# Decay matrix by ReLU and one mask multiply, gates and roots after a unit, x loaded earlier

## The diff under test

The causal mask leaves the exponent. Per decay matrix ScalarE computes relu(gcum - operand), exponentiates with scale -1 and VectorE multiplies all sixteen by the upper triangle. This and the exponentials of `eg` and `kdx` now come in ScalarE's program behind the taps of unit 3, ahead of the SiLUs. TensorE forms gates and roots after unit 1 instead of within it, the bias row within unit 2. GpSimd takes the roots of keys and queries in one operation (128x32) instead of two (128x16), and forms beta times the values right after it. SyncE issues x, the identity and the small table ahead of the third weight unit. A first ScalarE activation that used no data of the kernel is gone.

```diff
@@ -280,7 +280,7 @@
         M.kT = cout1[:, 0:1024].rearrange("p (j s) -> p j s", j=4)
         M.kq = cout1[:, 1024:3072].rearrange("p (j c w n) -> p j c w n", j=4, c=2, w=2)
         M.kd = tm[:, 0, 0:512]
-        M.triu, M.nstrict, M.ones, M.near, M.same, delta, M.cap = (tab[:, i, :] for i in range(7))
+        M.triu, M.nstrict, M.ones, M.near, M.same, delta, _ = (tab[:, i, :] for i in range(7))
         M.delta = delta[:, 0:BASE]
         M.ab = M.dU[:, 0:2, :].rearrange("p a n -> p (a n)")
         M.sa, M.eb = (gs[:, i:i + 16].rearrange("p (c h) -> p c h", c=2) for i in (0, 16))
@@ -442,7 +442,7 @@
                     w, a = ((0, 0), (0, 1), (1, 0))[n]
                     m = e.matmul(bank[b][:, c * S:c * S + S], W[w][:, h, k * 256 + c * 128:k * 256 + c * 128 + 128],
                                  H[a][:, k, :], start=n_ == 0, stop=n_ == len(order) - 1, skip_group_check=True)
-                    if mid and n_ == 35:
+                    if mid and n_ == 23:
                         mid()
                 m.then_inc(q.sem, q.tick(tile, ("unit", i)))
                 drain(b, by, name)
@@ -638,11 +638,6 @@
                     m.then_inc(q.sem, q.tick(("tm", w, c)))
                     drain(b, AC, ("sq" if w < 2 else "tm", w, c))
 
-            def roots_and_gates():
-                roots()
-                gates()
-                bias_row()
-
             def queries_and_keys():
                 token_major(0)
                 token_major(1)
@@ -651,9 +646,12 @@
             for u in range(6):
                 at_unit = pieced_unit if u < 4 else b_unit
                 at_unit(("conv", u), DV, ("cin", u),
-                        mid=(None, roots_and_gates, None, None, None, queries_and_keys)[u])
+                        mid=bias_row if u == 2 else queries_and_keys if u == 5 else None)
                 if u == 0:
                     gates_unit()
+                elif u == 1:
+                    gates()
+                    roots()
                 elif u == 3:
                     b = take("sums")
                     opened(b)
@@ -670,7 +668,7 @@
                             m = e.matmul(bank[b][:, i * 128:i * 128 + 128],
                                          M.graw[:, s:s + 1].broadcast_to([128, 128]), M.triu, start=True, stop=True)
                         m.then_inc(q.sem, q.tick(("decay", g)))
-                        drain(b, DV, ("dU", g))
+                        drain(b, AC, ("drop", g))
 
             c_block("z", x_in, [(AC, ("zz", t)) for t in range(2)], lambda: token_major(2))
             b_unit(("qk", 0), DV, ("qk", 0), to=0)
@@ -1222,8 +1220,6 @@
                                  scale=par("pre_mix")[:, k:k + 1]).then_inc(q.sem, q.tick(("xh", "in", k)))
 
             e.dma_start(M.small[:, 0:8], A["small"][:, 0:8]).then_inc(LD["pre"], 16)
-            q.wait_ge(PO, "half")
-            e.activation(M.lg, M.half[:, 0:8], ACT.Copy).then_inc(q.sem, q.tick("table"))
             for p in range(4):
                 leading_of_tokens(2 * p, 2 * p + 1)
                 hi_piece(p, 4)
@@ -1260,7 +1256,8 @@
                             q.sem, q.tick(("sq", w, c)))
 
             for u in range(6):
-                next_unit()
+                if u != 4:
+                    next_unit()
                 if u == 5:
                     token_major(0)
                     token_major(1)
@@ -1273,8 +1270,6 @@
                     e.activation(M.ea, par("A_log"), ACT.Exp).then_inc(q.sem, q.tick("ea"))
                     q.wait_ge(q, "sn1")
                     e.activation(M.sn, M.sn, ACT.Ln, bias=1.0).then_inc(q.sem, q.tick("sn2"))
-                if u == 4:
-                    silu_of(3)
                 q.wait_ge(DV, ("cin", u))
                 q.wait_ge(PO, "pad")
                 for i in range(2):
@@ -1282,9 +1277,25 @@
                     e.activation(M.cout[:, a, :], M.cin[:, a, 0:S], ACT.Copy,
                                  scale=cw[:, a, 0:1]).then_inc(q.sem, q.tick(("tap", a, 0)))
                 if u == 3:
+                    q.wait_ge(DV, "gc")
+                    e.activation(M.eg, M.gcum, ACT.Exp).then_inc(q.sem, q.tick("eg"))
+                    q.wait_ge(DV, "kdx0")
+                    e.activation(M.kdx, M.kdx, ACT.Exp).then_inc(q.sem, q.tick("kdx"))
+                    next_unit()
+                    for g in range(4):
+                        b = at["decay", g]
+                        q.wait_ge(PE, ("decay", g))
+                        for i in range(4):
+                            s = 4 * g + i
+                            e.activation(M.dU[:, s, :], bank[b][:, i * 128:i * 128 + 128], ACT.Relu, scale=-1.0,
+                                         bias=M.gcum[:, s:s + 1]).then_inc(q.sem, q.tick(("drop", g)))
+                    q.wait_ge(q, ("drop", 3))
+                    e.activation(M.dU[:], M.dU[:], ACT.Exp, scale=-1.0).then_inc(q.sem, q.tick("dexp"))
                     silu_of(0)
                     silu_of(1)
+                elif u == 4:
                     silu_of(2)
+                    silu_of(3)
                 elif u == 5:
                     silu_of(4)
                     silu_of(5)
@@ -1301,14 +1312,7 @@
             for c in range(2):
                 q.wait_ge(PE, ("z", c))
                 q.wait_ge(PO, ("rstd", "in", c))
-                e.activation(M.zz[:, c, :], bank[at["z", c]][:], ACT.Silu, scale=M.ms[:, c:c + 1]).then_inc(
-                    q.sem, q.tick(("zz", c)))
-            q.wait_ge(DV, ("dU", 3))
-            e.activation(M.dU[:], M.dU[:], ACT.Exp).then_inc(q.sem, q.tick("dexp"))
-            q.wait_ge(DV, "gc")
-            e.activation(M.eg, M.gcum, ACT.Exp).then_inc(q.sem, q.tick("eg"))
-            q.wait_ge(DV, "kdx0")
-            e.activation(M.kdx, M.kdx, ACT.Exp).then_inc(q.sem, q.tick("kdx"))
+                e.activation(M.zz[:, c, :], bank[at["z", c]][:], ACT.Silu, scale=M.ms[:, c:c + 1]).then_inc(q.sem, q.tick(("zz", c)))
             next_unit()
             for c in range(2):
                 for w, dst in enumerate((M.kT[:, :, c * 128:c * 128 + 128], M.kq[:, :, c, 0, :], M.kq[:, :, c, 1, :])):
@@ -1784,13 +1788,9 @@
                     e.tensor_copy(M.gcum, bank[b][:, 0:16]).then_inc(q.sem, q.tick("gc"))
                     q.wait_ge(q, "gc")
                     tt(M.kdx, bank[b][:, 16:32], M.gcum, ALU.subtract, "kdx0")
-                    for g in range(4):
-                        b = at["decay", g]
-                        q.wait_ge(PE, ("decay", g))
-                        for i in range(4):
-                            s = 4 * g + i
-                            stt(M.dU[:, s, :], bank[b][:, i * 128:i * 128 + 128], M.gcum[:, s:s + 1], M.cap,
-                                ALU.subtract, ALU.min, ("dU", g))
+                elif u == 4:
+                    q.wait_ge(AC, "dexp")
+                    tt(M.dU[:], M.dU[:], rep(M.triu, 16), ALU.mult, "dU")
                 elif u == 5:
                     next_unit()
                     for c in range(2):
@@ -1802,7 +1802,7 @@
                     ts(rk, rk, EPS, None, ALU.add, None, "rn1")
 
             next_unit()
-            q.wait_ge(PO, "rk")
+            q.wait_ge(PO, "rn")
             for c in range(2):
                 q.wait_ge(AC, ("tm", 1, c))
                 tt(heads(M.tm[:, c, 512:1024]), heads(M.tm[:, c, 512:1024]), bc(rk[:, c, :], 64), ALU.mult, ("nk", c))
@@ -1810,7 +1810,6 @@
                 tt(heads(M.kb[:, c, :]), heads(M.tm[:, c, 512:1024]), bc(M.beta[:, 8 * c:8 * c + 8], 64), ALU.mult,
                    ("kb", c))
             next_unit()
-            q.wait_ge(PO, "rq")
             for c in range(2):
                 tt(heads(M.tm[:, c, 0:512]), heads(M.tm[:, c, 0:512]), bc(rq[:, c, :], 64), ALU.mult, ("nq", c))
 
@@ -1820,7 +1819,7 @@
                 tt(M.kTa[:, 2 * u:2 * u + 2, :], halves(bank[at["qk", u]][:]), rep(M.rbc, 2), ALU.mult, ("qk", u))
 
             keys(0)
-            q.wait_ge(AC, "dexp")
+            q.wait_ge(q, "dU")
             tt(M.AT, M.dU[:], rep(M.nstrict, 16), ALU.mult, "dS")
             next_unit()
             next_unit()
@@ -2288,21 +2287,18 @@
             load_T(0)
             load_T(1)
             q.wait_ge(DV, "rn1")
-            for w, name in ((1, "rk"), (0, "rq")):
-                o = M.rn.rearrange("p (c w h) -> p c w h", c=2, w=2)[:, :, w, :]
-                tt(o, o, M.half[:, 0:16].rearrange("p (c h) -> p c h", c=2), ALU.pow, name)
+            root(M.rn, "rn")
+            for c in range(2):
+                o = heads(M.tm[:, c, 1024:1536])
+                q.wait_ge(AC, ("tm", 2, c))
+                q.wait_ge(DV, "beta")
+                tt(o, o, bc(M.beta[:, 8 * c:8 * c + 8], 64), ALU.mult, ("vb", c))
             q.wait_ge(AC, ("kT", 1, 2))
             q.wait_ge(AC, "kdx")
             tt(heads(M.kd), heads(M.tm[:, 0, 512:1024]), bc(M.kdx[:, 0:8], 64), ALU.mult, "kd")
             q.wait_ge(DV, "ab_")
             for h in range(2, 8):
                 load_T(h)
```

(13 more changed lines are left out.)

## What the kernel has to compute

```python
qkv = causal_depthwise_conv_silu(qkv, conv_w)
q, k, v = jnp.split(qkv, 3, axis=-1)
q = l2_normalize(q.reshape(B, S, H, dh)) * (dh ** -0.5)
k = l2_normalize(k.reshape(B, S, H, dh))
beta = jax.nn.sigmoid(b)
g = -jnp.exp(A_log) * jax.nn.softplus(a + dt_bias)
g_cum = jnp.cumsum(to_chunks(g), axis=-1)
decay = jnp.exp(jnp.where(causal, g_cum[..., :, None] - g_cum[..., None, :], -jnp.inf))
k_beta = kc * bc[..., None]
m = jnp.where(strict, jnp.einsum('bhnid,bhnjd->bhnij', k_beta, kc) * decay, 0.0)
...
attn_intra = jnp.einsum('bhnid,bhnjd->bhnij', qc, kc) * decay
```

## Where the time went without the edit

| what | value |
|---|---|
| median of three runs | 912.32 us (911.5 to 912.76) |
| the profiled execution | 912.32 us, span 910.5 us |
| PE busy | 894.7 us (98%) |
| DVE busy | 603.6 us (66%) |
| ACT busy | 456.6 us (50%) |
| POOL busy | 91.7 us (10%) |
| 51 to 60 us | PE 9.00, DVE 7.20, ACT 7.91 us busy |
| 77 to 90 us | PE 13.00, DVE 13.00, ACT 5.19 us busy |

### Profiler output for the unedited kernel

How to read it: one execution, slowest core, us unless ns; L and a number is a source line. 1 busy time by engine, 2 the same in 40 slices (tenths; PEclk the granted TensorE clock), 3 DMA queues, 4 the chain that set the end, 5 groups by cost and what they waited for, 6 DMA issues and landing times.

```text
span 910.5 us, 12741 instructions
## 1 busy us (share of the span) xinstructions
PE 894.7 (98%) x5426; PEld 762.0 (84%) x5426; DVE 603.6 (66%) x723; ACT 456.6 (50%) x554; POOL 91.7 (10%) x94
## 2 busy tenths in 40 slices
PE   7999999999999999999999999999999999999997
PEld 7989888888888887888888878778788888888886
DVE  4989985776666557687867565555656666564665
ACT  5665554555444446645444255453355555454443
POOL 2022122100000000000125310110100000000000
PEclk9999999999999999999999999999999999999999
DMA  9644523244555554644565535454454356455531
GB/s 330 233 171 186 174 66 117 93 162 185 186 190 198 200 198 185 219 163 163 185 231 185 185 123 187 153 185 167 160 200 166 139 179 234 174 183 225 185 139 46
DMA packets 26089, 160.45 MB, mean 176 GB/s; under 512 B 3577, under 2 KB 4233, under 8 KB 8241
## 3 DMA queue, kind: packets, MB, share of 16 engines
q1 hardware_dynamic: 23616, 153.40, 46.0%
q0 software_dynamic: 2272, 6.24, 2.1%
q10 hardware_dynamic: 144, 0.00, 0.0%
HBM read 158.57 MB, written 2.63 MB: 177 GB/s over the span
## 4 chain that ended last, share of the span: by engine, by line
PE 74%; DVE 16%; ACT 4%; issue 2%; DMA 1%; SPq 1%; POOL 1%; POOLq 0%; DVEq 0%; ACTq 0%
PE banks L501 31%; PE banks L469 20%; PE banks L472 10%; DVE t_wl L1618 6%; PE banks L573 3%; PE banks L529 2%; PE banks L1018 2%; DVE t_hold L1639 1%; DVE t_cout L1647 1%; DMA t_x<-in_x 1%; PE banks L764 1%; ACT t_wh L1138 1%; PE banks L412 1%; DVE t_xt L1639 1%; PE banks L968 1%
## 5 line engine op out<-in xcount | busy, mean ns | idle before, releaser
L1618 DVE TENSOR_TENSOR t_wl<-t_raw,t_wh 128x2048 fp32r<-128x2048 f32 x136 | 311.9, 2315 | 116.6 <-ACT t_wh L1138 115.5
L469 PE MATMUL banks<-t_hx,t_wh 128*128 128x512 f32 x992 | 312.0, 396 | 0.0
L1138 ACT CAST t_wh<-t_raw 128x2048 fp32r<-128x2048 f32 x136 | 255.7, 1906 | 12.4 <-DMA t_raw<-in_W 7.7
L472 PEld LDWEIGHTS banks<-t_hx,t_wl 128*128 128x128 f32 x992 | 186.3, 188 | 43.7
L472 PE MATMUL banks<-t_hx,t_wl 128*128 128x256 f32 x992 | 194.9, 278 | 0.0
L469 PEld LDWEIGHTS banks<-t_hx,t_wh 128*128 128x128 f32 x992 | 153.3, 189 | 2.4
L501 PE MATMUL banks<-t_wh,t_hx 128*128 128x512 f32 x320 | 102.3, 396 | 0.4 <-DVE t_wl L1618 0.4
L501 PEld LDWEIGHTS banks<-t_wh,t_hx 128*128 128x128 f32 x320 | 59.5, 188 | 13.4 <-DVE t_wl L1618 0.7
L501 PE MATMUL banks<-t_wl,t_hx 128*128 128x512 f32 x160 | 61.1, 390 | 0.0
L2250 POOL TENSOR_TENSOR t_st<-t_st,t_half 128x1 f32<-128x1 f32 (+1 forms) x18 | 10.6, 589 | 436.2 <-DVE t_st L1647 425.8
L1469 ACT COPY t_hold<-banks 128x512 f32<-128x512 f32 x28 | 16.4, 584 | 67.4 <-PE banks L472 56.3
(11 more groups left out here) (322 smaller groups left out, 1336.6 us busy)
## 6 DMA issues: line engine op xcount, KB each, us to landing
t_raw<-in_W SPq DMA_DIRECT2D x139, 1024.0 KB, 4.8
t_raw<-in_W SPq DMA_DIRECT2D x8, 256.0 KB, 6.9
t_raw<-in_W SPq DMA_DIRECT2D x4, 512.0 KB, 9.3
skew<-scr POOLq DMA_DIRECT2D x1, 1536.0 KB, 14.2
t_cout<-in_xT SPq DMA_DIRECT2D x4, 256.0 KB, 5.7
t_x<-in_x SPq DMA_DIRECT2D x2, 512.0 KB, 10.4
t_tab<-in_tab POOLq DMA_DIRECT2D x1, 640.0 KB, 5.1
out<-t_xt SPq DMA_DIRECT2D x2, 320.0 KB, 2.3
```

The costliest lines, as they stand in the source:

```text
L469: e.matmul(bank[b + c], M.wh[:, h, wk], M.hx[:, k, :, :].rearrange("p a s -> p (a s)"), start=k == 0, stop=False)
L472: m = e.matmul(bank[b + c][:, 0:S], M.wl[:, h, wk], M.hh[:, k, :], start=False, stop=k == 7)
L1138: e.copy(M.wh[:, h, :], M.raw[:, r, :]).then_inc(q.sem, q.tick(("hi", i)))
L1618: e.tensor_tensor(M.wl[:, h, :], M.raw[:, r, :], M.wh[:, h, :].bitcast(F32), ALU.subtract).then_inc(q.sem, q.tick(("lo", i)))
```

## Measured

Run time went up by 1.1%.

The changed kernel takes 922.16 us, the median of four runs (921.92 to 922.98), against 912.21 us for the kernel before, also the median of four (911.5 to 912.76): a ratio of 1.0111, 95% interval 1.0094 to 1.0129. The profiled execution took 923.39 us, its span 921.6 us.

A forecast was written before the change was run, and what follows sets the result against it. The prediction took VectorE, TensorE and ScalarE to set the pace in turns around 40 to 115 us; 7 us for the taps and 2.5 for the root make 9.5, rounded down to 9 for slack: 921 us, range 914 to 925.

The forecast's parts named there:

- VectorE gains 1.9 us from 4.21 saved and 2.28 given back: On VectorE: sixteen subtract-and-cap operations go, 4.21 us; one mask multiply, priced like a 128x2048 pass, comes, 2.28 us.
- Loading x earlier gives 1.7 us: At the start: x ahead of the third weight unit lets ScalarE square it sooner, an estimated 1.7 us.
- ScalarE's ReLUs take 4 us and two table loads of 1.28 us lie around them: On ScalarE before the SiLUs: sixteen ReLUs at 0.25 us, the big exponential of 1.92 us, two table loads of 1.28 us.
- Unit 4's taps come 7 us later, net: On ScalarE: waiting for gates, then ReLUs, exponential and table loads delay unit 4's taps 7 us, net of the earlier start.
- ScalarE already released VectorE's last taps: In the kernel before, around 40 to 115 us: VectorE's last convolution taps are already released by ScalarE; no size given.
- The stall of TensorE: TensorE's token transposes, needing the SiLUs in the middle of unit 5, stall about as long as the taps' 7 us.
- The merged root adds 2.5 us: On the chain before key normalisation: the root has twice the elements of the first one's 4.91 us, adding 2.5 us.
- The delay is carried to the end: Behind the root VectorE and TensorE have almost no idle time, so 7 and 2.5 us, 9.5, reach the end.
- The faster side, all of it in idle gaps, 908.7 us: ScalarE's added work fits its idle gaps and the root hides: 1.9 and 1.7 us gained, 908.7 us; faster 0.10.

## Looking back

### Why the prediction was right in its total and wrong in two of its terms

The prediction was 921 us, slower; measured 922.16. The largest single cause is that ScalarE, which runs in order, was given the wait for the gates, the ReLUs and the exponential ahead of the SiLUs and taps that VectorE and TensorE need next. With that order put back, and the ReLUs kept, the kernel took 917.09 us, 5.31 over the kernel before instead of 9.95. The second cause is the merged root on GpSimd: with the root alone split again the kernel took 918.46 us, 6.68 over.

The runs add up. Put back one at a time, ScalarE's order, the two roots and the late place of beta times the values return 4.64, 3.27 and 0.12 us, 8.03 together; with all three put back at once the kernel took 913.58 us, 1.84 over the kernel before, so 8.11 us are returned. What is left is 3.25 us that the ReLU form costs in the old order, less 1.41 us gained by the loads and gates. Each of these differences has an interval of about 1 to 2 us to either side.

Point by point:

- **VectorE gains 1.9 us from 4.21 saved and 2.28 given back.** The durations held (the multiply took 2.28 us), but nothing was gained: ahead of unit 4's taps VectorE waits 6.56 us for ScalarE. In the old order it gains nothing either: with ScalarE's order, the two roots and the late values put back, VectorE waits 4.12 us for TensorE behind the place where it was relieved.
- **Loading x earlier gives 1.7 us.** With the loads and the place of the gates alone changed the kernel took 910.33 us, 1.41 under before (0.5 to 2.2 by the interval). Nearly right; what x gives by itself was not tried.
- **ScalarE's ReLUs take 4 us and two table loads of 1.28 us lie around them.** The sixteen ReLUs took 4.22 us. One of the loads ran inside the wait for the gates, which ended only at 44.80, and cost nothing; the other lies on the path.
- **Unit 4's taps come 7 us later, net.** This term was too large: on ScalarE they came 4.45 us later (55.46 against 51.01), on VectorE 2.9, and the last taps 5.47 (63.50 against 58.03). Counted from the copy of the cumulative gates, which leaves out the earlier start, the last taps were delayed by 6.75 us. The sum counted both table loads, and it left out that before ScalarE stood idle for 3.38 us ahead of unit 4's taps, waiting for VectorE. The prediction also said that ScalarE already released VectorE's last taps, by its row at 51.42 us; that row is a tap of unit 4, and the one that released the last taps is at 57.60 us, so this holds, but by another row. The stall of TensorE, said to be about as long, was 7.60 us.
- **The merged root adds 2.5 us.** By itself it did: 7.43 us against 4.91. But this term was made to stand for the whole GpSimd side, which was too small. Two costs behind the root were missed. The values now run beside the first key products, which take 1.54 and 1.42 us instead of 0.71 and 0.69: 1.5 us more. And the stretch from the query products to the first product of the solve grew by 1.8 us, while TensorE worked at a lower clock. With the whole decay part undone and only GpSimd's side and the earlier start left, the kernel took 915.78 us, 5.41 more over before than with the earlier start alone.
- **The delay is carried to the end.** From the gates to the first product of the solve the delays sum to 6.75 + 2.53 + 1.55 + 1.83 = 12.66 us. In the two profiles the gates come 1.28 us earlier and the span is 11.1 us longer, so all but about 0.3 us is carried: a weight subtraction that before took 3.02 us beside the values now takes 2.28, which gives 0.74 back, and about 0.4 is lost elsewhere. The profiled execution of the changed kernel took 1.2 us more than the median, so the medians differ by 9.95 us only.
- **The faster side, all of it in idle gaps, 908.7 us.** It didn't come: even with the old order, two roots and late values the ReLU form took 913.58 us, 3.25 more than without it.

So the total was right by luck: by the timed runs the decay part on ScalarE, less the earlier start, cost 5.95 - 1.41 = 4.54 us where 7 was put, and the GpSimd side 5.41 us where 2.5 was put.

TensorE's clock is the piece that no term held. After 7.60 us without a matmul its granted clock was 0.58 in the stretch from 55 to 60 us, close to the lower of its two levels (1.2 and 2.4 GHz), and sixteen transposes took 3.81 us instead of 1.91; from 60 to 66 us it was 1.00 again. The Trainium skill, in "TensorE: Matmul & The Clock Gate", section "What's actually happening", puts it so: "the default state is throttled, and activity releases the throttle." The trace agrees: 1.00 before the wait, 0.58 behind it, 1.00 after work resumed. After the wait of 3.42 us for the query products the clock was 0.51 from 86 to 90 us, and eight transposes took 1.97 us instead of 1.09. With the root alone split that wait was 1.50 us, the clock stayed at 1.00 from 82 to 90 us, and the 1.8 us behind the query products were gone, apart from 1.69 us that these products themselves took longer beside the values; with the decay part undone and the merged root kept, the wait was 3.41 us, the clock 0.50 from 78 to 82 us, and that stretch was 2.0 us longer than with two roots and late values. So the lower clock and those 1.8 us come with the merged root. What the clock costs by itself at the end was not tried.

The slower key products fit the Trainium skill's "GPSIMD Engine Reference", section "Key points", by which GpSimd shares its SBUF interfaces with VectorE and contends with VectorE instructions that have two SBUF inputs. The runs agree: 1.54 us beside GpSimd's multiply, and 0.69 with that multiply moved away.

### What to carry to other kernels

Moving work from a full engine to one that is half idle over the span helps only if the stretch, and the place in the receiving engine's program, have room: here ScalarE was busy 50% of the span, yet 4.6 us were lost to its order. Ask too whether the relieved engine alone sets the pace: from 46 to 60 us TensorE was busy for all 14 us in the kernel before, and with the old order VectorE's saved 4.21 us turned into a wait of 4.12 us for it. Put work that waits for a late value behind the work that other engines wait for next, not ahead of it. Before merging two small operations into one, look at which half is waited for first: the merged one makes the urgent half wait for both.

### What the runs showed of the hardware that was not expected

- GpSimd's power operation takes longer with more columns: 16 columns took 4.91 us and, right after, 2.9 us (7.79 for both), 32 columns took 7.43. Both the first of the two and the merged one started beside a VectorE subtraction, which took its usual 2.28 us. Merging saved 0.36 us of GpSimd time and cost the waiting engine 2.5.
- A table load can run while the activation that needs it still waits for another engine, and then costs nothing: the load at 41.08 us ended at 42.36, the wait at 44.80.
- TensorE's lower clock showed up twice within 40 us on a kernel whose TensorE is busy 97% of the span, behind waits of 7.60 and 3.42 us.
